# A quarter of each weight subtraction moved from VectorE to GpSimd

**Profiler page.** One profiled execution on the slowest core, in us unless ns is written; L12 is line 12 of the kernel. 1 busy time (PEld: TensorE's weight loads), 2 busy tenths in 40 slices (PEclk: granted clock), 3 DMA queues, 4 the chain that ended last, 5 costly groups with the idle time before them and its releaser, 6 DMA issues.

```text
span 2244.4 us, 26185 instructions
## 1 busy us (share of the span) xinstructions
PE 2170.1 (97%) x10706; PEld 1747.6 (78%) x10706; DVE 1525.1 (68%) x1803; ACT 1098.9 (49%) x1102; POOL 58.1 (3%) x64
## 2 busy tenths in 40 slices
PE   8999999999999999999999999999999999999998
PEld 7578588875785787878788787888778786758997
DVE  4665644466656787888888886544488888546666
ACT  1233243312331676767677674434367674444554
POOL 0120000001200000000000000000000000100000
PEclk9999999999998999999999999999999999999999
DMA  8202364522023798989999896555479896316460
GB/s 315 75 1 76 137 219 150 206 100 75 1 76 132 269 368 312 371 302 363 340 346 370 322 372 238 188 188 187 174 278 370 312 370 232 121 38 221 173 225 20
DMA packets 209150, 484.44 MB, mean 216 GB/s; under 512 B 9200, under 2 KB 15088, under 8 KB 208112
## 3 DMA queue, kind: packets, MB, share of 16 engines
q1 hardware_dynamic: 209008, 482.50, 59.3%
HBM read 481.44 MB, written 1.05 MB: 215 GB/s over the span
## 4 chain that ended last, share of the span: by engine, by line
PE 85%; DVE 9%; ACT 3%; issue 2%; POOL 1%; DMA 0%; DVEq 0%; ACTq 0%; SPq 0%; POOLq 0%
PE bank L966 20%; PE bank L968 20%; PE bank L967 20%; PE bank L594 12%; PE bank L795 5%; PE bank L601 2%; PE bank L756 1%; DVE b_arena L1359 1%; DVE b_X L1365 1%; DVE e_lo L1842 1%; ACT e_hi L2247 1%; PE bank L873 1%; DVE b_XT L1359 1%; PE bank L711 1%; DVE b_arena L1365 1%
## 5 line engine op out<-in xcount | busy, mean ns | idle before, releaser
L1842 DVE TENSOR_TENSOR e_lo<-b_ring,e_hi 128x2048 fp32r<-128x2048 f32 (+1 forms) x407 | 924.8, 2280 | 345.8 <-ACT e_hi L2247 343.3
L2247 ACT ACTIVATE e_hi<-b_ring 128x2048 fp32r<-128x2048 f32 (+1 forms) x407 | 776.5, 1911 | 315.0 <-PE bank L968 310.9
L966 PE MATMUL bank<-e_hi,e_xh 128*128 128x512 f32 (+1 forms) x1200 | 475.1, 396 | 21.6 <-issue 10.2
L968 PE MATMUL bank<-e_hi,e_xl 128*128 128x512 f32 (+1 forms) x1200 | 468.4, 390 | 0.0
L967 PE MATMUL bank<-e_lo,e_xh 128*128 128x512 f32 (+1 forms) x1200 | 468.3, 390 | 0.0
L966 PEld LDWEIGHTS bank<-e_hi,e_xh 128*128 128x128 f32 x1200 | 228.3, 190 | 70.0 <-issue 24.0
L966 PE MATMUL bank<-e_hi,e_th 128*128 128x512 f32 x688 | 269.2, 391 | 0.4 <-DVE e_tl L1846 0.4
L967 PE MATMUL bank<-e_lo,e_th 128*128 128x512 f32 x688 | 268.0, 389 | 0.0
L968 PE MATMUL bank<-e_hi,e_tl 128*128 128x512 f32 x688 | 267.7, 389 | 0.0
L968 PEld LDWEIGHTS bank<-e_hi,e_xl 128*128 128x128 f32 x1200 | 228.1, 190 | 47.8
L967 PEld LDWEIGHTS bank<-e_lo,e_xh 128*128 128x128 f32 x1200 | 228.7, 191 | 45.0
(11 more groups left out here) (235 smaller groups left out, 2214.6 us busy)
## 6 DMA issues: line engine op xcount, KB each, us to landing
b_ring<-in_moe_w SPq DMA_DIRECT2D x168, 2048.0 KB, 9.8
b_ring<-in_ffn_w SPq DMA_DIRECT2D x15, 2048.0 KB, 8.4
b_ring<-in_w_in SPq DMA_DIRECT2D x14, 2048.0 KB, 10.0
b_ring<-in_w_up SPq DMA_DIRECT2D x12, 2048.0 KB, 8.0
b_ring<-in_w_down SPq DMA_DIRECT2D x6, 2048.0 KB, 8.5
b_ring<-in_w_o SPq DMA_DIRECT2D x4, 2048.0 KB, 7.8
b_gain<-in_gains SPq DMA_DIRECT2D x6, 1024.0 KB, 4.8
b_ring<-in_w_out SPq DMA_DIRECT2D x2, 2048.0 KB, 7.8
```

Of the source, the lines that this page charges most:

```text
L966: e.matmul(out, ah, bh, start=first, stop=False)
L968: return e.matmul(out, al, bh, start=False, stop=last)
L1842: e.tensor_tensor(lo, raw, r32(hi), ALU.subtract).then_inc(lo_dve.sem)
L2247: return e.activation(out, x, ACT.Copy)
```

**Starting point.**

- time, median of 3 runs: 2244.49 us (2241.09 to 2246.18)
- the profiled execution: 2246.18 us, span 2244.4 us
- mean granted TensorE clock: 0.981
- PE busy: 2170.1 us (97%)
- VectorE (DVE) busy: 1525.1 us (68%)
- of it the subtractions, L1842: 924.8 us, 407 of them, mean 2280 ns
- ScalarE (ACT) busy: 1098.9 us (49%)
- GpSimd (POOL) busy: 58.1 us (3%)
- one-tile expert: TensorE's start of the piece behind a turn of activations, and of the piece behind the next turn, six pieces on: 1262.37 to 1279.19 us
- HBM read: 481.44 MB, 215 GB/s over the span

**Computes.**

```python
def swiglu(x, w1, w3, w2):
    return (jax.nn.silu(x @ w1) * (x @ w3)) @ w2

def moe_swiglu(x, router_w, w1, w3, w2):
    ...
    top_v, top_i = lax.top_k(logits, TOP_K)
    gates = jax.nn.softmax(top_v, axis=-1)
    ...
    for e in range(N_EXPERTS):
        out = out + combine[:, e:e + 1].astype(t.dtype) * swiglu(t, w1[e], w3[e], w2[e])
```

**Patch.** VectorE subtracts the first 6/8 of a piece (1536 of 2048 elements a partition) and GpSimd the last 2/8, each with a semaphore of its own (`lo_dve`, `lo_pool`). TensorE waits for both before it takes the piece, and the load that reuses the ring slot waits for both. The first two pieces of each of the three feed-forward parts stay whole on VectorE (`cut` 8); GpSimd raises its semaphore by 2 for them.

```diff
-                        use(rows8(w, 512 * u, widths[u]), lo_dve(last[k]))
+                        use(rows8(w, 512 * u, widths[u]), lo_dve(last[k]), lo_pool(last[k]))
...
-        def split_views(p):
+        def split_views(p, cut):
             _, raw, size = pieces[p]
             hi, lo = e_hi[place(p)][:, 0:size], e_lo[place(p)][:, 0:size]
             if len(raw.shape) == 3:
-                return raw, hi.rearrange("p (c n) -> p c n", c=8), lo.rearrange("p (c n) -> p c n", c=8)
-            return raw, hi, lo
+                return raw, hi.rearrange("p (c n) -> p c n", c=8), lo.rearrange("p (c n) -> p c n", c=8), cut
+            return raw, hi, lo, size * cut // 8
...
             def take_piece(p):
                 e.wait_ge(*lo_dve(p))
+                e.wait_ge(*lo_pool(p))
                 return e_hi[place(p)], e_lo[place(p)]
...
-                split_rest((FF0_P, MOE_P)[l])
-                split_rest((FF0_P, MOE_P)[l] + 1)
+                split_rest((FF0_P, MOE_P)[l], 8)
+                split_rest((FF0_P, MOE_P)[l] + 1, 8)
...
-            def split_rest(p):
-                raw, hi, lo = split_views(p)
+            def split_rest(p, cut):
+                raw, hi, lo, at = split_views(p, cut)
                 e.wait_ge(*w_hi(p))
-                e.tensor_tensor(lo, raw, r32(hi), ALU.subtract).then_inc(lo_dve.sem)
+                e.tensor_tensor(lo[:, 0:at], raw[:, 0:at], r32(hi[:, 0:at]), ALU.subtract).then_inc(lo_dve.sem)
...
                         if p + 2 < ends:
-                            split_rest(p + 2)
+                            split_rest(p + 2, 6)
...
# GpSimd
+            def split_rest(p, cut):
+                raw, hi, lo, at = split_views(p, cut)
+                e.wait_ge(*w_hi(p))
+                e.tensor_tensor(lo[:, at:], raw[:, at:], r32(hi[:, at:]), ALU.subtract).then_inc(lo_pool.sem)
...
             mixer(0)
+            e.sem_inc(lo_pool.sem, 2)
+            for p in range(2, MOE_P):
+                split_rest(p, 6)
             mixer(1)
+            e.sem_inc(lo_pool.sem, 2)
             e.wait_ge(*flag_out(0))
             e.memset(acc, 0.0).then_inc(acc_zero.sem)
+            for p in range(MOE_P + 2, FF2_P):
+                split_rest(p, 6)
...
+            e.sem_inc(lo_pool.sem, 2)
+            for i in range(2, len(last_ff)):
+                split_rest(FF2_P + i, 6)
```

More of the change, by code:

```diff
@@ L448, in two_blocks @@
         wo_mm = sig("wo_mm", 4)
-        w_hi, lo_dve, piece = sig("w_hi", 1), sig("lo_dve", 1), sig("piece", 1)
+        w_hi, lo_dve, lo_pool, piece = sig("w_hi", 1), sig("lo_dve", 1), sig("lo_pool", 1), sig("piece", 1)
         silu, h_mul, h_turn, th_out, tl_out = (sig(n, 2) for n in ("silu", "h_mul", "h_turn", "th_out", "tl_out"))
@@ L497, in gated_uses @@
                     use(w2[512 * (u - 1):512 * (u - 1) + widths[u - 1], :].rearrange("(c p) n -> p c n", p=128),
-                        lo_dve(last[k]))
+                        lo_dve(last[k]), lo_pool(last[k]))
                     k += 1
@@ L535, in two_blocks @@
             n = FF2_AT + 3 * u
-            use(rows8(a["w_up_2"], 512 * u, 512), lo_dve(last_of[n]))
-            use(rows8(a["w_up_2"], FF2 + 512 * u, 512), lo_dve(last_of[n + 1]))
+            use(rows8(a["w_up_2"], 512 * u, 512), lo_dve(last_of[n]), lo_pool(last_of[n]))
+            use(rows8(a["w_up_2"], FF2 + 512 * u, 512), lo_dve(last_of[n + 1]), lo_pool(last_of[n + 1]))
             use(a["w_down_2"][512 * u:512 * u + 512, :].rearrange("(c p) n -> p c n", p=128),
-                lo_dve(last_of[n + 2]))
+                lo_dve(last_of[n + 2]), lo_pool(last_of[n + 2]))
         def slot(n, width=512):
@@ L2187, in last_feed @@
                     if i + 2 < len(last_ff):
-                        split_rest(FF2_P + i + 2)
+                        split_rest(FF2_P + i + 2, 6)
                     if kind == "d":
@@ L2239, in dve @@
             for p in range(2):
-                split_rest(FF2_P + p)
+                split_rest(FF2_P + p, 8)
             add_out(2, 0, 1.0)
@@ L2488, in split_round @@
             def split_round(p):
-                raw, hi, _ = split_views(p)
+                raw, hi, _, _ = split_views(p, 0)
                 e.wait_ge(*pieces[p][0])
```

**Outcome.** Run time went up by 0.81%.

| | before | after |
|---|---|---|
| median time | 2242.79 us (2238.56 to 2246.18, 4 runs) | 2261.68 us (2256.5 to 2265.41, 4 runs; 11 more lie between) |
| ratio | | 1.0081, 95% interval 1.0067 to 1.0095 |
| profiled execution: span, granted clock | 2244.4 us, 0.981 | 2257.6 us, 0.985 |
| a one-tile expert (the fifth), from its gather to the next one, at full clock | 126.41 us | 129.77 us |

The account below looks back on a forecast made before the run. The prediction took TensorE to set the pace, busy 97% of the span. It added 10 us on one-tile pieces and took 4 us off at expert borders: +6 us, 2250 us, range 2232 to 2285 us.

Parts of the forecast that it names:

- The sign that the prediction read in the trace before: A 128x2 TENSOR_SCALAR from SBUF took 0.45 us beside GpSimd's multiplications, 0.17 with GpSimd idle; read as the engines not being free.
- Sum of both passes: For each e_lo piece, VectorE's 1.75 us and GpSimd's 1.04 us, taken in turn, hold the shared SBUF side for 2.79 us.
- Spare time: In one-tile experts e_lo is ready 0.92 us before use; turn-taking makes it about 0.5 us later, so waits stay small.
- the term: Handover cost in one-tile experts: 0.04 us on each of 252 pieces, +10 us.
- the prediction's 252 pieces: The count of one-tile pieces charged 0.04 us each, +10 us together.
- The high end of its range: 2285 us, for a shared side that costs 0.15 us on each one-tile piece.
- Borders of the experts: At five to seven expert borders, two shorter subtractions each in VectorE's chain; 4 us taken off the forecast.
- five waits that the prediction counted: PE's three waits for e_lo and two for VectorE's queue, 10.9 us together, each placed at a border between two experts.
- the forecast's 4 us off: The gain expected at the expert borders from e_lo ready sooner, subtracted from the +10 us.
- The way to the other side: Engines overlap or VectorE always goes first; borders shrink 1.1 us each, shorter clock dip: 2235 us; faster by over 0.2%: 0.30.

**Why the prediction was right in direction and mechanism, and short in size.**

**The cause.** VectorE and GpSimd take turns where both read SBUF, so the two parts of a subtraction run one after the other and the rest term of a weight piece is ready later than when VectorE did it alone. GpSimd's 128x512 subtraction took 2.83 us beside VectorE's subtraction and 1.29 us where VectorE only wrote. With GpSimd writing its quarter without reading, and everything else of the change in place, the kernel took 2233.12 us where the kernel before, beside it, took 2241.52: 8.4 us faster, against 18.9 us slower with GpSimd's reads. At full clock an expert computed with one tile of tokens took 126.41 us before the change and 129.77 after; it took 126.39 again with GpSimd only writing, and 126.39 with VectorE only writing. So the turns at the reads are the whole of these 3.4 us. In the one expert with two tiles, where a piece has 24 matmuls and not 12, six pieces took TensorE 33.53 us before and after: there the delay stayed hidden. The Trainium skill says, in SBUF — State Buffer, Who interferes with whom, that a VectorE instruction with two SBUF inputs contends with a GpSimd instruction that reads SBUF but not with one that only writes; the runs agree in both halves, 2.83 us reading against 0.53 us writing, with VectorE at a steady 1.76 us beside the writing one. The sign that the prediction read in the trace before, a 128x2 VectorE pass of 0.45 us beside GpSimd against 0.17 without, is of a pass with one SBUF input, so it was no instance of two inputs; these runs are.

**Sum of both passes: right, in part by luck.** The prediction put 1.75 us on VectorE's 1536 elements, 1.04 on GpSimd's 512 and 2.79 on the turn. Measured were 1.76 us undisturbed, 2.83 for GpSimd's pass with its wait included, and 2.92 from VectorE's start to GpSimd's end (1269.03 to 1271.95). But GpSimd's subtraction alone took 1.29 us and not 1.04. The 1.04 was that of one form of its passes in the kernel before; a form with two tiles as inputs, as the subtraction has, was nearer:

```profile
L2703 POOL TENSOR_TENSOR b_arena<-b_arena,b_cst 128x512 f32<-128x512 f32 x12 | 15.1, 1274 | 80.5 <-DVE b_arena L1359 80.5
```

1.76 and 1.29 make 3.05 us; that the turn was 0.13 us shorter means that a little of the two passes ran side by side, and it made up for half of the price that was too low.

**Spare time: the step that failed.** The prediction said that `e_lo` was ready 0.92 us before its use and that 0.5 us of delay would leave only small waits, put at 0.04 us a piece. But the 0.92 us was read from one piece. Of the six pieces from one turn of activations (TensorE transposes them for the next product) to the next, two had about half of it before the change: the piece that ScalarE rounds right behind the turned activations (ready at 1267.45, used at 1267.95, 0.50 us) and the one behind it (ready at 1270.22, used at 1270.67, 0.45 us):

```profile
1267.93 2.29 DVE L1842 TENSOR_TENSOR e_lo<-b_ring,e_hi 128x2048 fp32r<-128x2048 f32 x1 [0.47 <-ACT e_hi L2247]
...
1270.67 0.39 PE L966 MATMUL bank<-e_hi,e_th 128*128 128x512 f32 x1
```

After the change the `e_lo` of the first of the two came 2.95 us after `e_hi` instead of 2.32, 0.63 us later. TensorE stopped for about 0.27 us there, once in six pieces, and started again 0.14 us after GpSimd's end. The matmuls after the stop were slightly further apart, 36 of them in 8.39 us against 8.16 before, and the six pieces took 17.36 us instead of 16.82. That is 0.09 us a piece, more than twice the term. And the prediction's 252 pieces are six experts of 42, while seven of the eight experts run with one tile: at 3.36 us an expert (129.77 against 126.41 us at full clock) they lose 23.5 us where the prediction had 10. The high end of its range was added up loosely too: 0.15 us on 252 pieces are 38 us, which gives 2282 us and not 2285.

**Borders of the experts: a gain that was not there.** The prediction took 4 us off because two shorter subtractions stood in VectorE's chain ahead of TensorE's first matmul of an expert. TensorE's idle time at the border to the fifth expert was 2.34 us before, 2.34 after and 2.34 with GpSimd only writing:

```profile
1248.29 0.47 PE L966 MATMUL bank<-e_hi,e_xh 128*128 128x512 f32 x1 [2.34 <-DVE e_lo L1842]
```

```profile
1251.77 0.47 PE L966 MATMUL bank<-e_hi,e_xh 128*128 128x512 f32 x1 [2.34 <-POOL e_lo L2797]
```

```profile
1241.92 0.47 PE L966 MATMUL bank<-e_hi,e_xh 128*128 128x512 f32 x1 [2.34 <-DVEq L2024]
```

Three releasers and one length, though VectorE's passes differ by 0.5 us: the releaser named is the last event that the profile knows, not what sets the wait. Before the change, the `e_lo` of the expert's first piece was ready at 1243.43, 4.86 us ahead of that matmul; the subtraction that the row names, done at 1248.02, is that of the second piece:

```profile
1241.14 2.29 DVE L1842 TENSOR_TENSOR e_lo<-b_ring,e_hi 128x2048 fp32r<-128x2048 f32 x1 [1.12 <-ACT e_hi L2247]
...
1245.74 2.28 DVE L1842 TENSOR_TENSOR e_lo<-b_ring,e_hi 128x2048 fp32r<-128x2048 f32 x1
```

One of the five waits that the prediction counted, 0.72 us at 746.67, was not at a border at all but inside the first expert. An expert begins with a branch on every engine; whether that sets the 2.34 us was not tried.

**What was given back.** 23.5 us lost in the one-tile experts against 18.9 in the whole. So the forecast's 4 us off stand beside 4.6 us that came back by another way, and that is luck. Part of the difference is TensorE's clock. In the profiled execution before, the matmuls behind some borders ran at a lower clock, after the change the same stretch did not, though TensorE had been idle for 2.73 us just ahead of it in both (windows of TensorE: us, busy us and matmuls, granted clock, DMA share, GB/s; before, then after, each 10 us behind the border between the second and the third expert; 1.00 is the higher of its two levels, 2.4 GHz, throughout, and 0.69 a mean with a part at the lower one, 1.2 GHz):

```profile
991.00:1001.00 10.00, 9.90 (x31) 0.69 0.59 210
```

```profile
992.00:1002.00 10.00, 9.76 (x43) 1.00 0.64 218
```

Twelve matmuls more in 10 us, at 0.227 us each some 2.7 us. It is not a gain that belongs to the change alone: the kernel before had a mean clock between 0.982 and 0.987 over 13 runs, with times from 2245.51 to 2236.75 us. The clock is also where GpSimd's writing run, with the experts at full clock no shorter, gained on the kernel before. The fourth expert, before and then in that run (columns: us; busy us and instructions of TensorE, its weight loads, VectorE, ScalarE and GpSimd; granted clock, DMA share, GB/s):

```profile
1107.22:1235.09 127.87, 125.53 (x580) 104.09 (x580) 109.33 (x69) 89.89 (x60) 0.00 (x0) 0.99 0.94 346
```

```profile
1102.31:1228.72 126.41, 124.07 (x580) 103.02 (x580) 88.77 (x69) 89.90 (x60) 22.13 (x43) 1.00 0.95 349
```

Its mean clock was 0.987 to 0.989 in four executions. What kept the clock up was not isolated: with VectorE only writing, one execution had 0.982 and 2240.39 us.

**The way to the other side.** The prediction gave 2235 us for the case that the engines overlap after all. With GpSimd's reads taken out that case was measured at 2233.12 us, and with VectorE's taken out at 2240.39 in one run. Shrinking borders are little more than one microsecond of it: TensorE's waits for weight pieces among the experts came to 21.1 us before and to 20.1 and 19.9 in these two.

**What to carry to other kernels.**

Splitting one two-input pass over SBUF between VectorE and GpSimd does not halve anything when both read SBUF: add the two times, and compare the sum with VectorE's whole pass (here 1.76 and 1.29 us alone and 2.92 for both in turn, against 2.29). Read the spare time of a buffer at its tightest pieces, here those that ScalarE rounds behind other work (0.50 and 0.45 us), and not at any one of them (0.92). And see whether the named releaser of a wait is what the waiting instruction needs: here it changed while the 2.34 us stayed, and making it shorter gained nothing.

**What the runs showed of the hardware.**

- Two passes that take turns overlap a little: GpSimd's 128x512 subtraction took 1.29 us with VectorE only writing, but ended 1.16 us after VectorE's end where it had started 0.05 us behind VectorE's (1271.95 against 1270.79). Which part of it ran during the wait was not tried.
- VectorE's passes are stretched in their turn, where GpSimd's started earlier: mean 1927 ns over 397 passes of 1536 elements against 1758 ns undisturbed, and 2144 ns for 1280 elements when GpSimd's part grew to 768.
- A TensorE stop of 0.27 us was followed by 36 matmuls in 8.39 us against 8.16, at a granted clock of 1.00, which nearly doubled its cost. Half of these 0.23 us lies in two steps, 0.31 us for the first matmul behind the stop and 0.26 for the first of the third piece (against 0.23 otherwise); what spaces them was not tried.
